# Output projection and routing of a mixture-of-experts step: selection inside the tile loop, the norm's scale behind the router, the last tile packed, two pieces of work moved past the stage's end

**Profiler page.** One profiled execution on the slowest core, in us unless ns is written; L12 is line 12 of the kernel. 1 busy time (PEld: TensorE's weight loads), 2 busy tenths in 40 slices (PEclk: granted clock), 3 DMA queues, 4 the chain that ended last, 5 costly groups with the idle time before them and its releaser, 6 DMA issues. The chain is left out here.

```text
span 1178.5 us, 16325 instructions
## 1 busy us (share of the span) xinstructions
PE 1056.8 (90%) x5923; PEld 861.3 (73%) x5924; DVE 588.1 (50%) x972; ACT 470.2 (40%) x736; POOL 139.6 (12%) x133
## 2 busy tenths in 40 slices
PE   4999999999999988878999359999999999999960
PEld 4789999998566666537887348888887888888840
DVE  4421532010366563325334555675599966649534
ACT  5421001012466552224222233455368745547324
POOL 0000000000100000000000021312234342223220
PEclk9999999999799998998999669999999999999985
DMA  5324121111440019757222654668799976789438
GB/s 207 126 96 195 55 54 54 55 45 61 121 116 1 1 31 294 200 162 236 112 103 117 229 186 138 206 240 285 235 388 392 381 232 210 262 299 395 124 72 320
DMA packets 104161, 207.34 MB, mean 176 GB/s; under 512 B 12648, under 2 KB 47249, under 8 KB 104075
## 3 DMA queue, kind: packets, MB, share of 16 engines
q1 hardware_dynamic: 96764, 179.89, 43.3%
q0 software_dynamic: 7344, 26.74, 8.8%
HBM read 175.75 MB, written 36.55 MB: 180 GB/s over the span
## 5 line engine op out<-in xcount | busy, mean ns | idle before, releaser
L602 PE MATMUL bank<-xT_hi,w_hi 128*128 128x384 f32 (+1 forms) x432 | 94.7, 327 | 0.0
L602 PE MATMUL bank<-xT_rest,w_hi 128*128 128x384 f32 (+1 forms) x432 | 93.9, 325 | 0.0
L602 PE MATMUL bank<-xT_hi,w_rest 128*128 128x384 f32 (+1 forms) x432 | 93.9, 325 | 0.0
L1788 DVE TENSOR_TENSOR down_rest<-w_down,down_hi 128x2048 fp32r<-128x2048 f32 x32 | 71.9, 2287 | 19.3 <-ACT down_hi L1783 18.4
L1907 POOL DMA_INDIRECT x_rows<-y_out,out_id x24 | 57.6, 2399 | 189.0 <-DVE rows L1962 173.2
L2015 PE MATMUL gate<-gate_hi,rowsT_hi 128*128 128x512 f32 x192 | 77.1, 402 | 0.7 <-ACT rowsT_hi L1921 0.7
L2016 PE MATMUL gate<-gate_rest,rowsT_hi 128*128 128x512 f32 x192 | 77.6, 404 | 0.0
L2050 PE MATMUL y<-down_hi,hidT_hi 128*128 128x512 f32 x192 | 76.9, 401 | 0.0
L2016 PE MATMUL up<-up_rest,rowsT_hi 128*128 128x512 f32 x192 | 75.7, 394 | 0.0
L2015 PE MATMUL up<-up_hi,rowsT_hi 128*128 128x512 f32 x192 | 75.3, 392 | 0.0
L2051 PE MATMUL y<-down_rest,hidT_hi 128*128 128x512 f32 x192 | 74.8, 390 | 0.0
(11 more groups left out here) (278 smaller groups left out, 2056.6 us busy)
## 6 DMA issues: line engine op xcount, KB each, us to landing
w_gate<-in_w_gate SPq DMA_DIRECT2D x16, 2048.0 KB, 12.7
w_up<-in_w_up SPq DMA_DIRECT2D x16, 2048.0 KB, 12.7
w_down<-in_w_down SPq DMA_DIRECT2D x16, 2048.0 KB, 14.0
stage<-in_w_in SPq DMA_DIRECT2D x6, 1536.0 KB, 7.3
k_cache<-in_cache_b_k SPq DMA_DIRECT2D x8, 768.0 KB, 8.2
bias_scratch<-bias_one_row SPq DMA_DIRECT2D x1, 5800.0 KB
mixT<-in_x_prompt SPq DMA_DIRECT2D x8, 512.0 KB, 4.0
x<-in_x_prompt SPq DMA_DIRECT2D x8, 512.0 KB, 4.0
```

Of the source, the lines that this page charges most:

```text
L602: ins = nc.tensor.matmul(bank[3 * (n % 2) + i][:, 0:m], w_tiles(wt, n // CH + 1)[:, k, cols], xt[:, k, c:c + m], start=(k == 0 and x == 0) ...
L1788: self.nc.vector.tensor_tensor(self.rest[which][half][:, k, :], self.raw[which][half][:, k, :], self.hi[which][half][:, k, :].bitcast(F32) ...
```

**Starting point.**

| what | value |
|---|---|
| time of the profiled execution | 1180.3 us |
| its span in the trace | 1178.5 us |
| TensorE busy over the span | 1056.8 us (90%) |
| TensorE busy, 620 to 640 us | 20.00 of 20 us, granted clock 1.00 |
| TensorE busy, 660 to 680 us | 3.03 of 20 us, clock 0.50; VectorE 16.14 us |
| TensorE busy, 680 to 700 us | 9.13 of 20 us, clock 0.59 |
| TensorE busy, 720 to 740 us | 19.98 of 20 us, clock 1.00 |
| last mixing matmul starts / ends | 650.78 (x2) / 651.40 us |
| residual add of the last tile (VectorE, 64 rows) | 654.71 us, 1.27 us |
| its norm: square, root, reciprocal, scale | 656.02 to 659.00 us |
| router matmuls of one tile | 1.86 us |
| MAX8 / index search, nine tiles, groups | 0.71 / 1.32 us |
| MAX8 / index search, nine tiles, experts | 0.79 / 1.40 us |
| first gather: row ids copied, issue, row copy starts | 687.98, 689.04, 693.54 us |
| GpSimd's out_id copy / row_id copy, mean | 1.40 / 0.18 us |
| first expert matmul | 696.95 us |
| weights of one kind for one expert | 2048 KB, 12.3 to 14.6 us to landing |

**Computes.**

```python
yp = yp + mp @ w_out[l]
x = rmsnorm(yp, norm_ffn[l])                      # x / sqrt(mean(x^2) + eps) * g
g_logits = x @ w_group + b_group                  # 4 groups
g_w, g_idx = top 1 of softmax(g_logits)
e_logits = x @ w_router + b_router                # 4 x 4 experts
e_w, e_idx = top 2 of the chosen group, softmax over the two, times g_w
y = sum over the 2 experts of e_w * ((silu(x @ w_gate) * (x @ w_up)) @ w_down)
```

**Change tried.** The norm's gain alone is applied ahead of the transpose, and the row's scale 1/rms is multiplied into the router's result and, on ScalarE, into the stored rows. The selection of tiles 0 to 2 and 3 to 4 is done inside the tile loop, and that of tiles 5 to 8 after it. The last tile's 64 rows of high part and 64 of rest stand beside each other as one 128-column stationary operand, so that two passes of matmuls do what three did; VectorE adds the two halves. The running sum over experts is one multiply by a mask and one reduction, and several small operations are joined. The split of the first expert's w_up on VectorE stands in the next stage, and the loads of the second expert's weights are issued there once the first gather has landed.

```diff
@@ SP
-            sp.wait_ge(mixed, TT)
+            sp.wait_ge(mixed, TT + 1)
             moe.load(sp, "up", 0, 0)
             moe.load(sp, "down", 0, 0)
-            for which in moe.names:
-                moe.load(sp, which, 1, 1)
@@ ScalarE, loop over tiles
-                if t >= 2:
-
-                    act.wait_ge(h_stored[t % 2], 16 * (t // 2))
-                    act.wait_ge(turned, 2 * t - 2)
-                nc.scalar.activation(hn[0:n, t % 2, :], x1[0:n, t % 3, :], ACT.Square, accum_out=stats[0:n, t, 0:1]).then_inc(squared, 1)
+                if t:
+                    act.wait_ge(squared, t)
+                squares = mix_rest[:, t % 2, :, :].rearrange("p k c -> p (k c)")
+                nc.scalar.activation(squares[0:n, :], x1[0:n, t % 3, :], ACT.Square, accum_out=stats[0:n, t, 0:1]).then_inc(squared, 1)
...
+                act.wait_ge(turned, 2 * t + 2)
+                act.wait_ge(gain_scale, 2 * t + 2)
+                nc.scalar.activation(hn[0:n, t % 2, :], hn[0:n, t % 2, :], ACT.Copy, scale=stats[0:n, t, 2:3]).then_inc(normed, 1)
@@ VectorE
-        SPLIT_AFTER = (4, 5)
+        SPLIT_AFTER, SELECT_AFTER = (2, 4), {3: (0, 3), 5: (3, 5)}
...
-                nc.vector.tensor_tensor(mix_rest[:, t % 2, :, 0:n], mixT[:, :, P * t:P * t + n], mix_hi[:, t % 2, :, 0:n].bitcast(F32),
+                rest = mix_hi[:, t % 2, :, n:2 * n] if t == QT_N else mix_rest[:, t % 2, :, 0:n]
+                nc.vector.tensor_tensor(rest, mixT[:, :, P * t:P * t + n], mix_hi[:, t % 2, :, 0:n].bitcast(F32),
...
-                step(nc.vector.tensor_tensor(logits[0:n, t, :], route[0:n, 32 * t:32 * t + NG + NE], b_route[0:n, :], ALU.add))
+                nc.vector.scalar_tensor_tensor(out=logits[0:n, t, :], in0=route[0:n, 32 * t:32 * t + NG + NE], scalar=stats[0:n, t, 2:3],
+                                               in1=b_route[0:n, :], op0=ALU.mult, op1=ALU.add).then_inc(logged, 1)
...
-                nc.vector.scalar_tensor_tensor(out=hn[0:n, t % 2, :], in0=x1[0:n, t % 3, :], scalar=stats[0:n, t, 2:3],
-                                               in1=norm_g[0:n, :], op0=ALU.mult, op1=ALU.mult).then_inc(normed, 1)
+                nc.vector.tensor_tensor(hn[0:n, t % 2, :], x1[0:n, t % 3, :], norm_g[0:n, :], ALU.mult).then_inc(gain_scale, 1)
+                dve.wait_ge(rooted, t + 1)
+                nc.vector.reciprocal(stats[0:n, t, 2:3], stats[0:n, t, 1:2]).then_inc(gain_scale, 1)
...
+                if t in SELECT_AFTER:
+                    select(*SELECT_AFTER[t])
             after_route(TT - 1)
+            select(5, TT)
@@ VectorE, selection: select(t0, t1) is the chain of before on tiles t0 to t1, with
-            step(nc.vector.tensor_scalar(chosen[:, :, :], chosen[:, :, :], -1.0, -MASK, ALU.add, ALU.mult))
-            for g in range(NG):
-                ins = nc.vector.tensor_tensor(e_in[:, :, EPG * g:EPG * g + EPG], logits[:, :, NG + EPG * g:NG + EPG * g + EPG],
-                                              chosen[:, :, g:g + 1].to_broadcast([P, TT, EPG]), ALU.add)
+                step(nc.vector.scalar_tensor_tensor(out=e_in[:, ts, :].rearrange("p t (g e) -> p t g e", g=NG),
+                                                    in0=chosen[:, ts, :].unsqueeze(3).to_broadcast([P, n, NG, EPG]), scalar=MASK,
+                                                    in1=logits[:, ts, NG:].rearrange("p t (g e) -> p t g e", g=NG), op0=ALU.mult, op1=ALU.add))
@@ VectorE, block numbers
-            for i in range(4):
-                d = 1 << i
-                nc.vector.tensor_copy(scan[:, i + 1, 0:d], scan[:, i, 0:d])
-                step(nc.vector.tensor_tensor(scan[:, i + 1, d:NE], scan[:, i, d:NE], scan[:, i, 0:NE - d], ALU.add))
+            step(nc.vector.tensor_tensor(ahead_blocks[:, :, :], ahead[:, :, :], blocks[:, :].unsqueeze(1).to_broadcast([P, NE, NE]), ALU.mult))
+            step(nc.vector.tensor_reduce(first_slot[:, :], ahead_blocks[:, :, :], AX.X, ALU.add))
...
-            for k in range(2):
-                step(nc.vector.tensor_tensor(pick[:, k, :, :], pick[:, k, :, :], place[:, :, :], ALU.mult))
-                step(nc.vector.tensor_reduce(slot_f[:, :, k], pick[:, k, :, :], AX.X, ALU.add))
+            step(nc.vector.tensor_tensor(pick[:, :, :, :], pick[:, :, :, :], place[:, :, :].unsqueeze(1).to_broadcast([P, 2, TT, NE]), ALU.mult))
+            step(nc.vector.tensor_reduce(slot_f[:, :, :].rearrange("p t k -> p k t"), pick[:, :, :, :], AX.X, ALU.add))
@@ VectorE, end of the stage
-            for c in range(2):
-                moe.split_rest(dve, "up", 0, 0, c)
...
-            step(nc.vector.tensor_scalar(occupied[:, :], numbers, 1.0, None, ALU.min))
-            step(nc.vector.tensor_scalar(occupied[:, :], occupied[:, :], -1.0, 1.0, ALU.mult, ALU.add))
-            step(nc.vector.scalar_tensor_tensor(out=occupied[:, :], in0=occupied[:, :], scalar=spare_no[:, 0:1], in1=numbers,
-                                                op0=ALU.mult, op1=ALU.add))
+            step(nc.vector.tensor_scalar(occupied[:, :], numbers, 0.0, spare_no[:, 0:1], ALU.is_equal, ALU.mult))
+            step(nc.vector.scalar_tensor_tensor(out=slot_ids[:, 0:MAXB], in0=occupied[:, :], scalar=-1.0, in1=numbers,
+                                                op0=ALU.add, op1=ALU.add))
@@ TensorE
+            def mix_last(weights, columns, first):
+
+                t = QT_N
+                if first:
+                    pe.wait_ge(added, t - 1)
+                    pe.wait_ge(mix_rest_made, t + 1)
+                for k in range(KD):
+                    for j in range(2):
+                        ins = nc.tensor.matmul(y[t % 2][j][0:columns, :], mix_hi[:, t % 2, k, 0:columns], weights[:, k, 512 * j:512 * j + 512],
+                                               start=(first and k == 0), stop=(k == KD - 1), skip_group_check=True)
+                ins.then_inc(mixed, 1)
...
-                pe.wait_ge(normed, t + 1)
+                pe.wait_ge(gain_scale, 2 * t + 1)
...
-            for t in range(TT):
+            for t in range(QT_N - 2):
                 turn_h(t)
-                if t + 2 < TT:
-                    mix(t + 2)
+                mix(t + 2)
                 router(t)
+            turn_h(QT_N - 2)
+            mix_last(w_out_hi, 2 * NB * NT, True)
+            turn_h(QT_N - 1)
+            router(QT_N - 2)
+            mix_last(w_out_rest, NB * NT, False)
+            router(QT_N - 1)
+            turn_h(QT_N)
+            router(QT_N)
@@ experts: SP, and VectorE ahead of its first rows
+            sp.wait_ge(gathered, 16)
+            for which in moe.names:
+                moe.load(sp, which, 1, 1)
...
+            for c in range(2):
+                moe.split_rest(dve, "up", 0, 0, c)
             fetch(FIRST)
```

More of the change, by code:

```diff
@@ L1373, in mix_out @@
         blocks_i = p.sb("blocks_i", [P, NE], I32)
-        scan = p.sb("scan", [P, 5, NE])
+        ahead = p.sb("ahead", [P, NE, NE])
+        ahead_blocks = p.sb("ahead_blocks", [P, NE, NE])
+        first_slot = p.sb("first_slot", [P, NE])
         ends_f = p.sb("ends_f", [P, NE + 1])
@@ L1404, in mix_out @@
         rooted = p.sem("rooted3")
+        gain_scale = p.sem("gain_scale")
+        logged = p.sem("logged")
         normed = p.sem("normed3")
@@ L1484, in _ @@
             nc.gpsimd.memset(zeros[:, :], 0.0).then_inc(consts, 1)
+            nc.gpsimd.memset(ahead_blocks[:, :, :], float(P)).then_inc(consts, 1)
+            pool.wait_ge(consts, 10)
+            nc.gpsimd.affine_select(out=ahead[:, :, :], in_=ahead_blocks[:, :, :], compare_op=ALU.is_gt, fill=0.0, base=0,
+                                    pattern=[[1, NE], [-1, NE]], channel_multiplier=0).then_inc(consts, 1)
         @block.scalar
@@ L1545, in after_route, with select @@
                 dve.wait_ge(routed, t + 1)
-                step(nc.vector.tensor_tensor(logits[0:n, t, :], route[0:n, 32 * t:32 * t + NG + NE], b_route[0:n, :], ALU.add))
+                nc.vector.scalar_tensor_tensor(out=logits[0:n, t, :], in0=route[0:n, 32 * t:32 * t + NG + NE], scalar=stats[0:n, t, 2:3],
+                                               in1=b_route[0:n, :], op0=ALU.mult, op1=ALU.add).then_inc(logged, 1)
+            def select(t0, t1):
+                ts, n = slice(t0, t1), t1 - t0
+                dve.wait_ge(logged, t1)
+                step(nc.vector.tensor_copy(g_pad[:, ts, 0:NG], logits[:, ts, 0:NG]))
+                for t in range(t0, t1):
+                    ins = nc.vector.max(g_top[:, t, :], g_pad[:, t, :])
+                step(ins)
+                for t in range(t0, t1):
+                    ins = nc.vector.max_index(g_index[:, t, :], g_top[:, t, :], g_pad[:, t, :])
+                step(ins)
+                if t1 == TT:
+                    nc.vector.tensor_tensor(g_shift[:, :, :], logits[:, :, 0:NG], g_top[:, :, 0:1].to_broadcast([P, TT, NG]), ALU.subtract).then_inc(shifted, 1)
+                step(nc.vector.tensor_copy(g_index_f[:, ts], g_index[:, ts, 0]))
```

(104 more changed lines are left out.)

**Outcome.** New time over old: 0.9896, so faster.

The changed kernel took 1168.06 us (median of 4 runs, 1167.83 to 1169.83) and the kernel before 1180.76 us in the same session (4 runs). The ratio is 0.9896 with a 95% interval of 0.9875 to 0.9917: 1.04% faster, 12.7 us between the medians. Between the two profiled spans, 1178.5 and 1168.1 us, lie 10.4 us.

What follows compares the result with a forecast made beforehand. TensorE bounds nearly everywhere, except a serial chain of mostly small VectorE operations from mixing's end to the first expert matmul. Savings 5.5 + 2.8 + 1.7 + 2.4 = 12.4 us, less 1.5, net 11: 1170.0 us, range 1165.0 to 1176.0.

Steps and rivals of the forecast that it cites:

- Last logits 5.5 us earlier: End of mixing: packed last tile saves 3.7 us, half its remaining matmuls overlap, scale behind router saves about 1.5 us.
- Selection 2.8 us shorter: From logits to picks, 7.0 us before: four tiles instead of nine save 5/9 of 4.2 us, joined masking 0.5 us.
- Counts to slots 1.3 us and joined slot sums 0.4 us: From picks to first slots, 4.6 us before: fewer, larger scan operations save 1.3 us, joined slot sums 0.4 us.
- Sums read as soon as they are ready, 1.8 us, and fewer operations on the ids, 0.6 us: Chain's end: VectorE no longer splits w_up before reading TensorE's slot sums, saving 1.8 us; shorter id chain saves 0.6 us.
- 1.5 us lost as the split of w_up runs beside the gather's issue: First gather: the 4.48 us VectorE split runs while GpSimd copies ids and issues it; mutual hindrance costs 1.5 us.
- this sign: A 1.40 us copy beside one of 0.18 us, taken to suggest that VectorE and GpSimd may hinder each other.
- The later loads of the second expert should still be in time: Expert stage: the second expert's 6 MB, loaded later, should still arrive in time; no cost was put in the sum.
- The rival: First experts: late loads, 12.3 to 14.6 us each, hold ScalarE; stalls return over 14 us, ending at 1183 us; no separate chance.

**Why the prediction was right, and where a term was off.**

The main cause of the measured outcome is that the serial chain between the end of mixing and the first expert matmul, in which TensorE mostly waits, got shorter. The new chain alone, with loads and split left where they were, took 0.9935 of the time of before (0.9914 to 0.9956) and brought the first expert matmul 7.85 us nearer; with both moves as well it is 0.9896 and 12.24 us.

The prediction was 1170.0 us, in a range of 1165.0 to 1176.0 us, and 1168.06 us was measured. It was a sum along that chain.

- *Last logits 5.5 us earlier* (packed last tile about 4, scale off the path 1.5). Measured 6.65 us. With the tile unpacked again alone, they came 4.44 us later; of the remaining 2.21 us, 2.16 us lie between the last tile's residual add and its logits, where the scale was taken off. Both parts right in kind, both sized too small. In the second the clock was not counted: in the kernel before, TensorE did the last tile's transposes at half clock, in 1.11 us, and with the new norm and the tile unpacked in 0.76 us.
- *Selection 2.8 us shorter.* Measured 2.77 us (7.01 to 4.24 us from logits to picks). With the selection put back behind the loop alone it was 6.65 us, and the tile loop was no faster for it.
- *Counts to slots 1.3 us and joined slot sums 0.4 us.* Measured 1.34 and 0.38 us. Counted operations at the length of their rows were good to 0.1 us.
- *Sums read as soon as they are ready, 1.8 us, and fewer operations on the ids, 0.6 us.* Measured 2.33 us together (7.25 to 4.92 us).
- *1.5 us lost as the split of w_up runs beside the gather's issue.* Measured 1.24 us: the issue took 2.26 instead of 1.12 us. With the split behind the first rows it took 1.13 us. The prediction had inferred the hindrance from one copy of 1.40 us on GpSimd beside another of 0.18 us; over the whole expert stage the medians of these two copies are 0.18 and 0.77 us, so that this sign was a weak one. The loss did not reach the end of the kernel: without it the span was the same in the one run there is, 1168.2 and 1168.1 us, as TensorE then waited 2.22 us for the hidden values `hid` in the first block instead of 0.71 us.
- *The later loads of the second expert should still be in time; nothing was put in the sum for them.* This is the step that missed: they were not quite in time (next point), and what the move is for was not in it. In the kernel before, these 6 MB had kept the DMA engines busy until about 688 us (busy share 0.83 from 687 to 688 us and 0.12 in the next), and the old chain asked for its gather only after that, at 689.04 us. The new chain asks at 676 us. With the loads put back alone they filled the DMA engines until 685 us, and the gather's rows came 8.57 us after its issue instead of 5.74 us. So the moved loads are worth 2.83 us at the first gather, but only because the chain became shorter: on the old chain both moves together brought 0.93 us at the first expert matmul and no measurable time (0.9989, 0.9972 to 1.0007). The two parts of the change are not additive: 7.85 and 0.93 us alone, 12.24 us together. The prediction's sum came out without this because it priced the whole change, in which the first gather runs alone as it did before; for the shorter chain without the moved loads the same sum would have been some 3 us too high, as the gather then took 7.51 us instead of 4.50 us.
- *The rival, loads so late that the first experts stall and the kernel ends at 1183 us.* Its mechanism is there, its size was far off. ScalarE waited 1.7 and 0.9 us for the second expert's weights, and TensorE 0.71 us in the first block, by another way than thought: the second gather runs beside the loads, and VectorE's splits stand behind the copy of its rows and ahead of `hid`. TensorE waited in this place, 0.71 to 2.22 us, in all five kernels with the loads behind the first gather, and in none of the three with the loads ahead of it. At the end of the first block the changed kernel is still 11.98 us ahead of the kernel before, and the one with the loads put back 9.57 us.

At the first expert matmul the sum was 10.9 us and 12.24 us were measured; 1.15 us of the difference is the logits. That the profiled spans differ by 10.4 us, so near to the sum, is luck: 0.71 us of drift ahead of tile 6 and 1.13 us behind the first expert matmul, which the sum did not have, more than cancel the logits' error. The medians differ by 12.7 us. Of the 1.13 us only 0.26 us arise in the first block, the wait of 0.71 us less what an earlier return of the full clock gave. Another 0.54 us go with a wait of 0.52 us for `hid` some 250 us later, which the two traces with the shorter chain and the loads ahead of the gather have as well (0.49 and 0.88 us), so that it is not the loads' new place; 0.33 us lie behind the last block and have no cause that was found.

**What to carry to other kernels.**

A serial chain of small operations between two stages that keep TensorE busy can be priced row by row, and each link removed is time at the end. But look at what else is in flight at the new, earlier time: a transfer that used to be over before the chain's end now lies under it, and moving it out of the way is worth something only together with the shorter chain. When one wait is shortened, look for the next thing that its successor needs (here the second gather), for that decides how much of the gain arrives. So read the gain behind the first block of the next stage, and not at its first matmul.

**What was not expected of the hardware.**

- The issue of one indirect gather by GpSimd took 1.13 us with VectorE idle and 2.26 us beside a VectorE subtraction of two SBUF operands.
- TensorE's granted clock stood at 0.50 (1.2 GHz) from 660 to 685 us in the changed kernel. In the kernel before it stood there too, but rose to 1.00 from 685 to 688 us, behind the 4.11 us of slot sums and with TensorE idle, and fell again before the first expert matmul; why is open. It was back at full speed 3.98 us after the first expert matmul in the changed kernel (spacing 0.43 us up to 689.40 us, 0.23 us from there) and 5.16 us after it in the kernel before (702.11 less 696.95).
- The start of the output projection drifted by 3.65 us between eight profiles (533.48 to 537.13 us) though nothing ahead of it differs, more than most single links are worth. Distances from a landmark right ahead of the edit resolve some tenths of a microsecond (last logits at 16.42 to 16.87 us in the five kernels that share that part) where the times do not.
